# One level's masks ahead of the work between levels, retention split in two jobs, and a first norm tile by tile among the first weight splits

## What was changed

It does four things. In the inverses, GpSimd issues the masks of level n before its part of the jobs of the points behind level n-1, and its last points after the loop. The retention job is split in `retain` (scores and weights) and `attend` (their product with v), with a projection or another job between; the list then has 25 jobs and not 21, so jobs fall on other points: the two `retained` jobs, on the 10th and 12th point before, are both on the 12th, and `g` and `z` projections lie between the retentions. The last three memory projections come behind the decays of pairs 1 to 3 and not 0 to 2. And the first stage uses the norm of the other stages: tile by tile, the gain broadcast to all rows, the split of the first slabs among its parts, the product by rows; the loads for the transposed gains go, x comes as two loads with the first slabs between them, and `mem_norm` comes with the later small loads.

```diff
@@ -558,16 +552,28 @@
                 if t:
                     e.wait_ge(*out_squared.at(r, 0, n))
                 e.op.activation(unread[:, n, :], out_of(t, n), ACT.Square, accum_out=ssq[:, 2 * t + n:2 * t + n + 1]).then_inc(out_squared.step(r, t, n), 1)
-            if following is None:
-                return
+            if following is not None:
+                squares_scalar(e, r, t)
+                scaled_scalar(e, r, t)
+                kept_scalar(e, r, t, following)
+
+        def squares_scalar(e, r, t):
             for n in range(2):
-                e.wait_ge(*out_added.at(r, t, "sum", n))
-                e.wait_ge(*out_squared.at(r, t, n))
+                if r == START:
+                    e.wait_ge(*((x_landed[t], 16) if t == 0 else rows_scaled.at(r, 0, "squares", n)))
+                    e.wait_ge(x_landed[t], 16)
+                else:
+                    e.wait_ge(*out_added.at(r, t, "sum", n))
+                    e.wait_ge(*out_squared.at(r, t, n))
                 e.op.activation(unread[:, n, :], x[:, t, half(n)], ACT.Square, accum_out=ssq[:, 4 + 2 * t + n:5 + 2 * t + n]).then_inc(rows_scaled.step(r, t, "squares", n), 1)
+
+        def scaled_scalar(e, r, t):
             e.wait_ge(*root_taken.at(r, t))
             for g in range(2):
                 e.wait_ge(*out_added.at(r, t, "scaled", g))
                 e.op.mul(stage_scratch[:, t, half(g)], stage_scratch[:, t, half(g)], inv_rms[:, 2 + t:3 + t]).then_inc(rows_scaled.step(r, t, g), 1)
+
+        def kept_scalar(e, r, t, following):
             for g in range(2 if following else 1):
                 e.wait_ge(*columns_turned.at(r, t, g))
                 if following:
@@ -591,11 +597,14 @@
             for n in range(2):
                 e.wait_ge(*out_added.at(r, t, "gained", n))
                 V.scalar_tensor_tensor(x[:, t, half(n)], stage_scratch[:, t, half(n)], inv_rms[:, t:t + 1], x[:, t, half(n)], MUL, ADD).then_inc(out_added.step(r, t, "sum", n), 1)
-            if following is None:
-                return
+            if following is not None:
+                scaled_vector(e, r, t)
+
+        def scaled_vector(e, r, t):
+            V = e.op
             e.wait_ge(pre_landed, pre_n.get(r, 0))
             for n in range(2):
-                e.wait_ge(*out_added.at(r, t, "sum", n))
+                e.wait_ge(*(out_added.at(r, t, "sum", n) if r != START else (x_landed[t], 16)))
                 V.scalar_tensor_tensor(stage_scratch[:, t, half(n)], x[:, t, half(n)], ROOT_D, pre_w[:, half(n)], MUL, MUL).then_inc(out_added.step(r, t, "scaled", n), 1)
                 if n == 0:
                     e.wait_ge(*rows_scaled.at(r, t, "squares", 1))
...
@@ -627,22 +636,22 @@
                 e.wait_ge(*out_added.at(r, t, "mean"))
                 e.op.tensor_tensor(inv_rms[:, t:t + 1], inv_rms[:, t:t + 1], minus_half[:, 0:1], ALU.pow).then_inc(root_taken.step(r, t, "out"), 1)
                 if following is not None:
-                    e.wait_ge(*columns_made.at(r, t, "mean"))
-                    e.op.tensor_tensor(inv_rms[:, 2 + t:3 + t], inv_rms[:, 2 + t:3 + t], minus_half[:, 0:1], ALU.pow).then_inc(root_taken.step(r, t), 1)
-
-
-        staging = pre_w[:, 0:P]
+                    scaled_pool(e, r, t)
+
+        def scaled_pool(e, r, t):
+            e.wait_ge(*columns_made.at(r, t, "mean"))
+            e.op.tensor_tensor(inv_rms[:, 2 + t:3 + t], inv_rms[:, 2 + t:3 + t], minus_half[:, 0:1], ALU.pow).then_inc(root_taken.step(r, t), 1)
+
+
         late_staging = memv[:, 0, 0:256].rearrange("p (a b) -> p a b", a=2)
-        START = ("start", 0)
...
         def setup_sync(e):
-            e.op.dma_start(x[:, :, :], a["x"][0].rearrange("(t p) d -> p t d", p=P)).then_inc(first_landed, 16)
-            e.op.dma_start(consts[:, 0:P], a["consts"][:, 0:P]).then_inc(first_landed, 16)
-            r = 0
-            for name in FIRST:
-                v = flat_rows(a[name])
-                e.op.dma_start(staging[r:r + v.shape[0], :], v).then_inc(first_landed, 16)
-                r += v.shape[0]
+            for t in range(NT):
+                e.op.dma_start(x[:, t, :], a["x"][0, P * t:P * t + P, :]).then_inc(x_landed[t], 16)
+                if t == 0:
+                    load_pre(e, START, a["norm_pre"][0, 0])
+                    e.op.dma_start(ident, a["consts"][:, 0:P]).then_inc(ident_landed, 16)
+                fetch_cuts(e, t + 1)
 
         def late_sync(e):
             e.op.dma_start(consts[:, P:], a["consts"][:, P:]).then_inc(setup_landed, 16)
@@ -655,39 +664,36 @@
                 e.op.dma_start(dst[:, :], a[name].rearrange("l d h -> (l d h)").partition_broadcast(P)).then_inc(setup_landed, 16)
             e.op.dma_start(gnw[:, :], a["gdn_norm"].rearrange("l d -> (l d)").partition_broadcast(P)).then_inc(setup_landed, 16)
 
-        FIRST_LOADS, LATE_LOADS = 2 + len(FIRST), 3 + len(VECS) + 4
+        LATE_LOADS = 3 + len(VECS) + 4
 
         def setup_tensor(e):
-            e.wait_ge(first_landed, 16 * FIRST_LOADS)
-            _, clear = banks.take("gains", (4,), [gains_set.at()])
-            e.op.transpose(psum[:, 4, 0:96], staging[0:96, :], ident[0:96, 0:96]).then_inc(gains_turned.step(), 1)
-            banks.restart()
-            banks.claim(4, [gains_set.at()])
-            for t in range(NT):
-                norm_tensor(e, START, t, stage_scratch, WORK4)
+            e.wait_ge(ident_landed, 16)
+            turn_tensor(e, START, 0, True)
 
         def setup_scalar(e):
-            e.wait_ge(first_landed, 16 * FIRST_LOADS)
-            e.wait_ge(*gains_set.at())
-            for t in range(NT):
-                root_scalar(e, START, t, x, stage_scratch, [])
-            for t in range(NT):
-                norm_scalar(e, START, t, x, stage_scratch, xnT, True)
+
+            e.wait_ge(*half_set.at())
+            e.op.activation(unread[:, 0, 0:1], minus_half[:, 0:1], ACT.Square).then_inc(table_loaded.step(), 1)
+            e.wait_ge(*table_loaded.at())
+            for t in range(NT):
+                squares_scalar(e, START, t)
+            for t in range(NT):
+                scaled_scalar(e, START, t)
+                cut_hi(e, t + 1)
+                kept_scalar(e, START, t, True)
 
         def setup_vector(e):
-            e.wait_ge(*gains_turned.at())
-            e.op.tensor_copy(gains[:, :], psum[:, 4, 0:96]).then_inc(gains_set.step(), 1)
-            e.wait_ge(*gains_set.at())
-            for t in range(NT):
-                root_vector(e, START, t)
-            for t in range(NT):
-                norm_vector(e, START, t, xnT, 0, True)
+            for t in range(NT):
+                scaled_vector(e, START, t)
+            for t in range(NT):
+                cut_lo(e, t + 1)
+                keep_vector(e, START, t, True)
 
         def setup_pool(e):
             e.op.memset(minus_half[:, :], -0.5).then_inc(half_set.step(), 1)
             e.wait_ge(*half_set.at())
             for t in range(NT):
-                root_pool(e, START, t)
+                scaled_pool(e, START, t)
 
 
         ang, turns, red = (memkT[:, k, :] for k in range(3))
...
@@ -888,7 +894,7 @@
         def ffn_tensor(e, r, ready, turn, split_after, late=False):
             T = e.op
             for i in range(GROUPS):
-                if i == 0 and turn:
+                if i == 0:
                     ffn_rows_tensor(e, r, ready, turn)
                     continue
                 two = [banks.take((r, i, j), WORK4, [ffn_hidden.at(r, i, j)]) for j in range(2)]
@@ -900,16 +906,13 @@
                         for point in clear:
                             e.wait_ge(*point)
                         for k in range(KD):
-                            if i + j + o == 0:
-                                for t in range(NT):
-                                    e.wait_ge(*ready[t][k // 4])
                             m = mm3(T, psum[:, b, 256 * o:256 * o + 256], [w[h][:, k, P * j:P * j + P] for h in range(2)],
                                     [x_hl[:, h, k, :] for h in range(2)], k == 0, k == KD - 1)
                         if j == 1:
                             m.then_inc(ffn_product.step(*key, "spent"), 1)
                         elif o == 1:
                             m.then_inc(ffn_product.step(*key, 0), 1)
-                    if i == 1 and o == 0 and turn:
+                    if i == 1 and o == 0:
                         ffn_turn_tensor(e, r)
                 if late:
                     for s in late_steps(i):
...
@@ -1183,9 +1186,14 @@
                     else:
                         e.wait_ge(*inv_product.at(key, s, "w", n - 1))
                     e.op.tensor_tensor(st["LM"], st["L"], mk, MUL).then_inc(inv_masked.step(key, s, n), 1)
-                between(e, 2 * n - 1 if n else 0)
-                if n:
-                    between(e, 2 * n)
+
+                if n == 1:
+                    between(e, 0)
+                elif n > 1:
+                    between(e, 2 * n - 3)
```

(87 more changed lines are left out.)

## The computation

```python
for l in range(DEPTH):
    h = swiglu(rms_norm(x, norm_pre[l, 0]), ffn1_gate[l], ffn1_up[l], ffn1_down[l])
    x = x + 0.5 * rms_norm(h, norm_post[l, 0])
    h = parallel_head_groups(rms_norm(x, norm_pre[l, 1]), cos, sin, w_in[l], ...)
    x = x + rms_norm(h, norm_post[l, 1])
    h = memory_cross_attention(rms_norm(x, norm_pre[l, 2]), rms_norm(mem, mem_norm[l]), ...)
    x = x + rms_norm(h, norm_post[l, 2])
    h = swiglu(rms_norm(x, norm_pre[l, 3]), ffn2_gate[l], ffn2_up[l], ffn2_down[l])
    x = x + 0.5 * rms_norm(h, norm_post[l, 3])

def retention_direction(q, k, v, log_gamma, strict):      # in parallel_head_groups
    scores = einsum('bhnid,bhnjd->bhnij', q, k) * dmat
    o_intra = einsum('bhnij,bhnje->bhnie', scores, v)
    ...
def gdn_direction(q, k, v, g, beta):                      # in parallel_head_groups
    lower = where(strict, einsum('bhnid,bhnjd->bhnij', k_beta, k) * decay, 0.0)
    sol = lax.linalg.triangular_solve(lower, rhs, lower=True, unit_diagonal=True)
    ...
```

## Baseline

| | us |
|---|---|
| median of 3 executions | 2127.45 (2126.92 to 2128.0) |
| the profiled execution's own time | 2129.33 |
| its span in the trace | 2127.5 |
| TensorE busy in the span | 1960.7 (92%) |
| ScalarE: cast of one slab (L405, mean) | 1.904 |
| VectorE: subtraction of one slab (L412, mean) | 2.288 |
| GpSimd: one mask (L1185, median) | 1.276 |
| TensorE: eight transposes of one normed tile (L486) | 1.97 |

### Its profile

How to read it: one execution, slowest core, us unless ns; L and a number is a source line. 1 busy time by engine, 2 the same in 40 slices (tenths; PEclk the granted TensorE clock), 3 DMA queues, 4 the chain that set the end, 5 groups by cost and what they waited for, 6 DMA issues and landing times. The chain is left out here.

```text
span 2127.5 us, 28303 instructions
## 1 busy us (share of the span) xinstructions
PE 1960.7 (92%) x12409; PEld 1739.0 (82%) x12409; DVE 952.9 (45%) x1292; ACT 773.7 (36%) x1077; POOL 215.9 (10%) x206
## 2 busy tenths in 40 slices
PE   6999898889899999999998988899999988878998
PEld 6999787777588998999877878588999867746997
DVE  5564453222456545544364133446544223335554
ACT  5354321132355335433321122245333224115443
POOL 0000004222000000000005132000000022200000
PEclk9999999999999999999999999999999988579999
DMA  8562643311436655554542311236554521005552
GB/s 305 179 189 89 192 135 85 94 40 60 140 107 205 192 179 190 182 182 140 177 125 86 99 59 41 92 107 221 185 182 141 173 65 55 1 21 184 192 183 75
DMA packets 210772, 284.48 MB, mean 134 GB/s; under 512 B 7896, under 2 KB 186329, under 8 KB 210521
## 3 DMA queue, kind: packets, MB, share of 16 engines
q1 hardware_dynamic: 210649, 282.67, 41.5%
HBM read 281.60 MB, written 1.05 MB: 133 GB/s over the span
## 5 line engine op out<-in xcount | busy, mean ns | idle before, releaser
L461 PE MATMUL psum<-x_hi_lo,weights_hi 128*128 128x256 f32 x1600 | 454.3, 284 | 7.8 <-DVE weights_lo L412 5.6
L463 PE MATMUL psum<-x_hi_lo,weights_lo 128*128 128x256 f32 x1600 | 453.5, 283 | 0.0
L462 PE MATMUL psum<-x_hi_lo,weights_hi 128*128 128x256 f32 x1600 | 453.4, 283 | 0.0
L412 DVE TENSOR_TENSOR weights_lo<-weight_ring,weights_hi 128x2048 fp32r<-128x2048 f32 x180 | 403.3, 2288 | 98.0 <-ACT weights_hi L405 97.9
L405 ACT CAST weights_hi<-weight_ring 128x2048 fp32r<-128x2048 f32 x180 | 332.7, 1904 | 25.2 <-DVE xnT L1887 10.8
L461 PEld LDWEIGHTS psum<-x_hi_lo,weights_hi 128*128 128x128 f32 x1600 | 307.7, 192 | 10.5 <-DVE weights_lo L412 8.5
L462 PEld LDWEIGHTS psum<-x_hi_lo,weights_hi 128*128 128x128 f32 x1600 | 307.7, 192 | 1.8
L463 PEld LDWEIGHTS psum<-x_hi_lo,weights_lo 128*128 128x128 f32 x1600 | 307.6, 192 | 0.0
L461 PE MATMUL psum<-weights_hi,h_hi_lo 128*128 128x512 f32 x480 | 187.9, 391 | 1.1 <-DVE h_hi_lo L2751 1.1
L462 PE MATMUL psum<-weights_lo,h_hi_lo 128*128 128x512 f32 x480 | 187.4, 390 | 0.0
L463 PE MATMUL psum<-weights_hi,h_hi_lo 128*128 128x512 f32 x480 | 186.8, 389 | 0.0
(11 more groups left out here) (449 smaller groups left out, 2775.0 us busy)
## 6 DMA issues: line engine op xcount, KB each, us to landing
weight_ring<-in_ffn_gate SPq DMA_DIRECT2D x44, 1024.0 KB, 5.5
weight_ring<-in_ffn_up SPq DMA_DIRECT2D x44, 1024.0 KB, 5.4
weight_ring<-in_ffn_down SPq DMA_DIRECT2D x44, 1024.0 KB, 5.0
weight_ring<-in_w_in SPq DMA_DIRECT2D x44, 1024.0 KB, 5.8
weight_ring<-in_mlp_w SPq DMA_DIRECT2D x32, 1024.0 KB, 5.5
weight_ring<-in_w_out SPq DMA_DIRECT2D x12, 1024.0 KB, 4.9
weight_ring<-in_xattn_k SPq DMA_DIRECT2D x8, 1024.0 KB, 5.4
weight_ring<-in_xattn_v SPq DMA_DIRECT2D x8, 1024.0 KB, 5.2
```

Of the source, the lines that this page charges most:

```text
L412: e.op.tensor_tensor(w_lo[:, slot_of(key), :], ring_t[:, slot_of(key), :], hi_of(key).bitcast(F32), SUB).then_inc(lo_cut.step(key), 1)
L461: T.matmul(o, l[0], r[0], start=start, stop=False)
L462: T.matmul(o, l[0], r[1], start=False, stop=False)
L463: return T.matmul(o, l[1], r[0], start=False, stop=stop)
```

## On the chip

Faster: a run takes 2.6% less time than it did.

| | before | after |
|---|---|---|
| median, us (4 runs each) | 2127.72 (2126.92 to 2134.61) | 2073.54 (2072.97 to 2074.72) |
| ratio, 95% interval | | 0.9739 (0.9718 to 0.976) |
| profiled execution's own time, us | 2129.33 | 2074.72 |
| its span, us | 2127.5 | 2072.9 |
| TensorE busy, us | 1960.7 in 12409 instructions | 1936.7 in 12412 |

The gain of the span is 54.6 us. Only 30.6 of it are time in which TensorE had stood still; the other 24.0 are busy time, for nearly the same number of instructions.

A forecast was written before the change was run, and what follows sets the result against it. TensorE was taken to be held up by the order of work on other engines. The terms -6.5 -16 -17 -10 +11 sum to -38.5, so 2089 us, rounded to 2090, range 2075 to 2107.

The forecast's parts named there:

- -6.5 from the start: First stage: slab work between parts of tile 0's norm brings the first product 9.5 us earlier, about 3 given back.
- -16 from masks issued ahead: Mixers' inverses: nearly all 16.0 us of TensorE's waits for masks above the first level go, with masks issued once buffers are free.
- -17 from retention weights with a projection between scores and use: Mixers: a projection of 7.07 us between scores and use removes nearly all 17.0 us of waits for retention weights.
- -10 from memory projections a step later: Before the mixers' inverses: one projection, about 7 us, follows the last decay, where 7.5 us were idle; 5 us gained per mixer.
- +11 from two `retained` jobs in one level: Mixers' last level: two chained jobs with no projection beside them lengthen the transposes' wait by about 5.5 us, +11 in all.
- The four terms on waits: Mixers: masks above the first level -16, retention weights -17, first-level masks -10, both `retained` jobs in the last level +11.
- the vector engine's chain: Ahead of the mixers' first-level masks: this chain, no longer stretched, still limits, so only 5 us a mixer is counted.
- about 3: First stage: turns of tile 1 and of the hidden rows come behind the earlier first product and cost about 3 us.
- way to slower: Start's slabs no sooner, rotary steps behind masks, projections only moving waits, mixers' ends 15 us more: about 2138 us; slower 0.03.

## Afterwards

### Why the prediction was wrong

The forecast was 38.5 us less, in five terms: -6.5 from the start, -16 from masks issued ahead, -17 from retention weights with a projection between scores and use, -10 from memory projections a step later, and +11 from two `retained` jobs in one level. Measured were 54.2 us less (2127.72 to 2073.54), just below the range.

**The main cause is twofold: TensorE stood still 30.6 us less (166.8 to 136.2), and was busy 24.0 us less (1960.7 to 1936.7) for nearly the same instructions, at a granted clock that fell less (mean 0.953 to 0.963).** The prediction priced each wait by its length and had no term for the clock behind it; this is the step that failed. Where the kernel of before was given constant products to do in the waits of its two mixers, and no work was taken away, the inverses of the first mixer fell from 160.59 to 155.98 us and the clock there rose from 0.95 to 1.00. Without these products TensorE was busy there for 136.1 us and not 144.06, as long as in the changed kernel (135.77). This agrees with the Trainium skill, "TensorE: Matmul & The Clock Gate", section "HAM oscillation — how this bites in real kernels", which has a wait between bursts of products start the next burst at the lower clock (1.2 of 2.4 GHz). Its case has waits for DMA, longer than the shortest here.

Of the 24.0 us of busy time 16.7 are the inverses of the first two mixers, the stretches behind the waits that were taken away (144.06 to 135.77, and 147.23 to 135.77 less 3.1 that came with the first stage's new norm alone). The other 7.3 (these 3.1, and 4.2 ahead of the inverses of the third layer's mixer) came with that norm alone as well, which touches neither place: their cause is open (below).

**The four terms on waits were about right in sum.** They come to -32 us, and in the mixers, where they act, TensorE's standing still fell by 32 us (30.6 in the whole span).
- Masks ahead alone: standing still fell by 6.2, 6.1 and 2.6 us in the inverses of the three layers' mixers, 14.8 for a forecast of 16. Busy time fell there by 3.6, 3.7 and 4.4 us besides (though 3.1 of the second figure came with the new first norm alone too), and the kernel took 2104.05 us for 2129.02.
- Retention split alone: the weights' 8.5 us in the first mixer went, and the wait at the last level grew from 1.9 to 8.3 us, 6.4 for a forecast of 5.5. Net 2.1 us less standing still, but 6.3 us less time.
- Memory projections alone: the 7.5 us ahead of the first inverse product fell to 0.6 in each mixer, while the masks of the other systems came to be waited for; all waits for first-level masks together fell from 17.6 to 5.9 us, 11.7 for a forecast of 10. What is left of them ends with GpSimd's masks and not, as the forecast said, with the vector engine's chain.

**The start gave nothing for a forecast of -6.5 us.** The first product came at 18.9 us and not at 14, since ScalarE squares both tiles before it scales the first, and the second tile's load ended at 11.4; that is 4.9 us of the term. Behind it TensorE also waits 2.4 us that the forecast lacked. Busy time there is 3.0 us more, the forecast's "about 3", but by luck: the transposes of tile 1 and of the hidden rows are 1.6 us of it (1.04 and 0.60), and nearly all the rest is slow work behind that wait, where the clock was 0.58 for 4 us and products began 0.21 us apart and not 0.12. At that wait the SiLU of the first hidden rows stands behind the cast of a fifth slab, which waits for its DMA until 30.8 us: its load is issued at 22.4 us, behind a 2 MB load of constants and the small loads, with the DMA engines 97% busy up to 36 us. Taking tile 0 through first did not help: the first product came at 15.4, and the mixer began at 215.1 us all the same (214.25 before the change), because TensorE then waited 3.2 us ahead of tile 1's transposes, with slow work behind it. A kernel with that slab loaded sooner was not tried.

So two errors went opposite ways: the missing clock (16.7 us, or 24.0 with the part that is open) and the missing gain of the start (6.5 us); without the second the measured time would lie further below the range. The 2138 us that the forecast names for its way to slower does not follow from its figures: 15 us more alone would be 2142.

**What stays open.** Some of the gain belongs to no part. With the new first norm alone the kernel measured 2122.60 us for 2129.02, though its first stage ended at the same time; its trace shows the gain in the inverses of the second layer's mixer (160.60 for 164.03 us) and ahead of the inverses of the third layer's mixer (95.08 for 99.31), both of them code that was not touched, at a higher granted clock. The changed kernel has the same 4.2 us at the same place. The kernel of before took 2124.83 to 2135.38 us in its executions and each kernel has one trace, so it is not shown how much of this belongs to a kernel and how much to one execution, nor why the clock falls there for a longer or a shorter time. The parts' single gains (6.4, 19.0, 25.0 and 14.6 us by medians) add up to 65 and not to 54; such stretches count in several of them. In the first mixer's inverses, which the new first norm left as they were (160.79 us), the parts do add up: standing still fell by 6.2 and 2.1 us and rose by 1.1, in all 7.2 as in the changed kernel, and busy time fell by 3.6, 4.2 and 1.5, in all 9.3 for 8.3. The Trainium skill, "TensorE: Matmul & The Clock Gate", section "What's actually happening", says that one kernel has more or fewer slow products at its start from run to run. No run here shows that; the stretches above lie far behind the start.

### What to carry to other kernels

Price a wait of a nearly full TensorE by its length and by the slow work behind it: here some 21 us of waits in a mixer, once filled, gave back 7.9 us of busy time. Read a part's gain in the stretch that it changes, with busy time, standing still and granted clock apart; a total can move by 6 us from stretches that were not touched. An earlier first product is worth nothing while waits behind it take up what it won, here for a slab behind other loads in the DMA queue and for a slab's low part.

### What the runs showed of the hardware

Some waits of 2.4 to 2.6 us were followed by a lower clock, and some were not. In the kernel before, by busy time of the engines and the granted clock (third number from the right): the 6 us behind the wait of 7.5 us for masks; a stretch with two waits of 2.57 and 2.56 us for retention weights; one with two of 2.61 and 0.78 us.

```profile
350.00:356.00 6.00, 6.00 (x34) 5.95 (x34) 4.83 (x7) 0.00 (x0) 6.00 (x5) 0.61 0.00 0
...
438.00:450.00 12.00, 6.87 (x54) 6.33 (x54) 6.43 (x10) 3.70 (x4) 0.00 (x0) 1.00 0.28 89
464.00:474.00 10.00, 6.61 (x36) 5.45 (x35) 2.69 (x5) 4.38 (x6) 0.80 (x1) 0.83 0.00 0
```

Behind the first of the two waits in the middle row the clock stayed at 1.00; behind the second it was 0.57 over the next 4 us (450 to 454). In the changed kernel's first stage the 4 us behind the wait of 2.41 us ran at 0.58; with tile 0 first, the 5 us behind a wait of 1.69 us there ran at 1.00. With the waits filled, the first row reads:

```profile
350.00:356.00 6.00, 5.47 (x37) 4.41 (x36) 5.61 (x7) 0.00 (x0) 6.00 (x5) 1.00 0.00 0
```

and the mean clock of that mixer's inverses was 1.00. And the same code behind the same waits ran in 99.31 us at a mean clock of 0.93 in the kernel before (99.33 with the masks ahead alone), in 97.41 us at 0.95 in the changed kernel with tile 0 first, and in 95.08 to 95.14 us at 0.96 in the changed one, in the other three parts alone and with the waits filled.
